# Out2 begins with the attention features; the delta rule's norm and gate run in steps beside it

**Profile.** The page is one execution under the profiler, slowest core; times in us unless marked ns, Lnnn a source line. Parts: engine busy times, 40 slices in busy tenths (PEclk is TensorE's granted clock), DMA queues, the critical chain, the costliest instruction groups (busy, mean ns, idle before and its releaser), DMA issues. The chain is left out here.

```text
span 3630.5 us, 48966 instructions
## 1 busy us (share of the span) xinstructions
PE 3219.1 (89%) x19720; PEld 2455.5 (68%) x19720; DVE 2143.0 (59%) x3268; ACT 1133.9 (31%) x1839; POOL 729.7 (20%) x623
## 2 busy tenths in 40 slices
PE   8999889998787788888887789999997898998999
PEld 8984589996232244334333238989997798998889
DVE  5599865447555555555555546446967555554554
ACT  4373444342121011110111104333444344343443
POOL 1012000005545444444444530000000000000000
PEclk9999999999999999999999999999998899998999
DMA  6544345358999999999999994553440055443344
GB/s 232 179 156 136 125 142 166 129 192 358 420 420 420 420 419 419 419 419 419 420 420 420 420 385 155 185 207 108 134 134 2 2 175 175 140 131 125 116 134 163
DMA packets 173720, 884.01 MB, mean 243 GB/s; under 512 B 24632, under 2 KB 27192, under 8 KB 106432
## 3 DMA queue, kind: packets, MB, share of 16 engines
q0 software_dynamic: 75888, 546.87, 36.4%
q1 hardware_dynamic: 97600, 334.08, 27.8%
q10 hardware_dynamic: 16, 0.02, 0.0%
HBM read 874.59 MB, written 6.31 MB: 243 GB/s over the span
## 5 line engine op out<-in xcount | busy, mean ns | idle before, releaser
L394 DVE TENSOR_TENSOR held_trailing<-weight_ring,held_leading 128x1024 fp32r<-128x1024 f32 x440 | 537.4, 1227 | 471.1 <-ACT held_leading L389 468.3
L389 ACT ACTIVATE held_leading<-weight_ring 128x1024 fp32r<-128x1024 f32 x440 | 464.0, 1058 | 751.4 <-PE lin_in_acc L560 239.9
L2592 PE MATMUL gather_banks<-one_store,gather_spread 128*128 128x512 f32 x1120 | 516.3, 606 | 148.4 <-DMA one_store<-in_peer_v,gather_index 148.4
L2747 DVE SCALAR_TENSOR_TENSOR one_store<-one_store,gather_inv_col,gather_hn 128x2048 f32<-128x2048 f32 x140 | 329.1, 2351 | 315.1 <-DMA one_store<-in_peer_u,gather_index 315.1
L2592 PEld LDWEIGHTS gather_banks<-one_store,gather_spread 128*128 128x128 f32 x1120 | 206.3, 192 | 450.6 <-issue 408.6
L2592 PE MATMUL gather_banks<-gather_expert_rows,gather_spread 128*128 128x512 f32 x896 | 412.6, 606 | 105.5 <-DMA gather_expert_rows<-in_peer_v,gather_index 105.5
L2747 DVE SCALAR_TENSOR_TENSOR gather_expert_rows<-gather_expert_rows,gather_inv_col,gather_hn 128x2048 f32<-128x2048 f32 x116 | 272.6, 2350 | 251.1 <-DMA gather_expert_rows<-in_peer_u,gather_index 251.1
L2592 PEld LDWEIGHTS gather_banks<-gather_expert_rows,gather_spread 128*128 128x128 f32 x896 | 165.1, 192 | 343.9 <-issue 311.7
L2523 POOL DMA_INDIRECT one_store<-in_peer_u,gather_index x140 | 220.3, 1573 | 430.6 <-PE gather_banks L2592 308.2
L2667 ACT ACTIVATE gather_spread<-consts,gather_coef 128x128 f32<-128x128 f32 x252 | 83.7, 392 | 657.6 <-DVE gather_coef L2685 467.3
L560 PE MATMUL lin_out_acc<-lin_out_parts,held_leading 128*128 128x256 f32 x1280 | 234.2, 286 | 12.3 <-DVE held_trailing L394 6.5
(11 more groups left out here) (734 smaller groups left out, 6398.0 us busy)
## 6 DMA issues: line engine op xcount, KB each, us to landing
weight_ring<-in_w_in SPq DMA_DIRECT2D x176, 512.0 KB, 3.5
weight_ring<-in_w_out SPq DMA_DIRECT2D x112, 512.0 KB, 3.5
weight_ring<-in_w_att SPq DMA_DIRECT2D x64, 512.0 KB, 3.9
weight_ring<-in_w_gate SPq DMA_DIRECT2D x40, 512.0 KB, 3.5
weight_ring<-in_w_key SPq DMA_DIRECT2D x32, 512.0 KB, 3.5
weight_ring<-in_w_value SPq DMA_DIRECT2D x32, 512.0 KB, 3.5
weight_ring<-in_w_query SPq DMA_DIRECT2D x32, 512.0 KB, 3.6
weight_ring<-in_w_o SPq DMA_DIRECT2D x32, 512.0 KB, 4.4
```

The source lines that it names most:

```text
L389: self.nc.scalar.activation(leading, x, ACT.Copy).then_inc(self.led, 1)
L394: return self.nc.vector.tensor_tensor(trailing, x, leading.bitcast(F32), ALU.subtract)
L2592: mm = nc.tensor.matmul(total[:, q], spread[:, turn_of[i] % spreads], row_at(n)[:, q * WIDE:(q + 1) * WIDE], start=pick == 0, stop=pick == ...
L2747: v.scalar_tensor_tensor(out=row_at(n), in0=row_at(n), scalar=inv[:, t:t + 1], in1=hn[:, t], op0=ALU.mult, op1=ALU.mult, accum_out=dots[:, ...
```

**Old kernel.**

| what | us or share |
|---|---|
| profiled execution, span | 3630.5 |
| PE busy | 3219.1 (89%) |
| DVE busy | 2143.0 (59%) |
| ACT busy | 1133.9 (31%) |
| delta rule's last PE work, 2884.98 to 2891.77 | granted clock 0.99 |
| norm: 32 sums on PE from 2894.06 | 5.89, granted clock 0.61 |
| norm: 16 transposes on PE from 2901.65 | 3.67, granted clock 0.50 |
| trailing part of one weight piece on DVE (line 394) | 1.23 |
| product's first 3.75 us on PE from 2911.85 | granted clock 0.50 |

**Computes.**

```python
def gdn_branch(q, k, v, b, a, gate, conv_w, a_log, dt_bias, out_gain):
...
    o = (o_fwd + o_bwd).transpose(0, 2, 1, 3)
    o = rms_norm_2(o, out_gain) * jax.nn.silu(gate.reshape(bsz, seq, GDN_HEADS, GDN_DV).astype(F32_2))
    return o.reshape(bsz, seq, GDN_HEADS * GDN_DV).astype(gate.dtype)

def even_layer(x, mem, rel_table, norm_g, w_in, conv_w, a_log, dt_bias, gdn_gain, dq_gain, dk_gain, lam, subln,
               mem_norm, mem_w_kv, mem_qn, mem_kn, w_out, lambda_init):
...
    y = jnp.concatenate([
        gdn_branch(gq, gk, gv, gb, ga, gg, conv_w, a_log, dt_bias, gdn_gain),
        diff_attention(dq, dk, dv, dg, rel_table, dq_gain, dk_gain, lam, subln, lambda_init),
        memory_attention(mq, mg, mem, mem_norm, mem_w_kv, mem_qn, mem_kn),
    ], axis=-1)
    return x + y @ w_out
```

**Patch.** The stage `close_delta` goes. `paired_linear`, which another product of the kernel already uses, takes the place of `linear`: it works on tiles 0 and 1 together, first with the six pieces of attention features for both tiles (12 steps), then with the four pieces of the delta rule's features, and then on tiles 2 and 3 as before. The norm and gate are cut into steps, of which one runs on each engine behind each of the first 12 pieces. The weights are laid out in the new order ahead of the launch.

```diff
--- before.py
+++ after.py
@@ -3603,61 +3603,90 @@
         delta_items(k, q, kk, k_tok, v_tok, beta, log_decay, out, spare[:, 16:32])
 
 
-def close_delta(k, y, gate, gain, x_back):
...
+class DeltaNormBeside:
+
+
+    def __init__(self, k, s, y, gate, gain, x_back):
+        self.k, self.y, self.gate, self.gain, self.x_back = k, y, gate, gain, x_back
+        n = 8 * TILES
+        self.sq, self.scale = s.sb("late_sq", [P, 2, 2, SEQ]), s.sb("late_scale", [P, n])
+        self.sums, self.rows = s.ps("late_sums", [P, WIDE])[:, 0:n], s.ps("late_rows", [P, 2, 2, SEQ])
+        self.inverse = InverseRoot(k.nc, s, n, "late")
+        self.squared, self.summed, self.inverted, self.spread, self.applied, self.opened, self.gated, self.step = (
+            s.sem(f"late_{x}") for x in ("squared", "summed", "inverted", "spread", "applied", "opened", "gated", "step"))
+
+    def ready(self, eng, j):
+        eng.wait_ge(self.gated, j + 1)
+
+    def residual_here(self, dve):
+        dve.wait_ge(self.x_back, 32)
+
+    def on_scalar(self, act):
+        nc = self.k.nc
+        yield
+        for g in range(4):
+            if g >= 2:
+                act.wait_ge(self.summed, g - 1)
+            nc.scalar.activation(self.sq[:, g % 2], self.y[:, 2 * g:2 * g + 2], ACT.Square).then_inc(self.squared, 1)
+            if g % 2 == 1:
+                yield
+        yield
+        self.inverse.on_scalar(act)
+        yield
+        for g in range(4):
+            gate = self.gate[:, 2 * g:2 * g + 2]
+            nc.scalar.activation(gate, gate, ACT.Silu).then_inc(self.opened, 1)
+            if g % 2 == 1:
+                yield
+
+    def on_tensor(self, pe):
+        nc, k = self.k.nc, self.k
+        yield from idle(2)
+        for g in range(4):
+            pe.wait_ge(self.squared, g + 1)
+            for j in range(2):
+                for t in range(TILES):
+                    at = (2 * g + j) * TILES + t
+                    mm = nc.tensor.matmul(self.sums[:, at:at + 1], self.sq[:, g % 2, j, t * P:(t + 1) * P], k.const("ones")[:, 0:1],
+                                          start=True, stop=True)
+            mm.then_inc(self.summed, 1)
+            if g % 2 == 1:
+                yield
+        yield from idle(2)
+        pe.wait_ge(self.inverted, 1)
+        for g in range(4):
+            if g >= 2:
+                pe.wait_ge(self.applied, g - 1)
+            for j in range(2):
+                for t in range(TILES):
+                    at = (2 * g + j) * TILES + t
+                    mm = nc.tensor.transpose(self.rows[:, g % 2, j, t * P:(t + 1) * P], self.scale[:, at:at + 1].to_broadcast([P, P]),
+                                             k.const("ident"))
+            mm.then_inc(self.spread, 1)
+            if g % 2 == 1:
+                yield
+
+    def on_vector(self, dve):
+        v, ch = self.k.nc.vector, Chain(dve, self.step)
+        yield from idle(3)
+        dve.wait_ge(self.summed, 4)
+        self.inverse.average(dve, ch, self.sums, P)
+        yield from idle(2)
+        self.inverse.refine(dve, ch, self.scale[:], self.inverted)
+        yield
+        for g in range(4):
+            here = slice(2 * g, 2 * g + 2)
+            dve.wait_ge(self.spread, g + 1)
+            v.scalar_tensor_tensor(out=self.y[:, here], in0=self.y[:, here], scalar=self.gain, in1=self.rows[:, g % 2],
+                                   op0=ALU.mult, op1=ALU.mult).then_inc(self.applied, 1)
+            dve.wait_ge(self.opened, g + 1)
+            dve.wait_ge(self.applied, g + 1)
+            v.tensor_tensor(self.y[:, here], self.y[:, here], self.gate[:, here], ALU.mult).then_inc(self.gated, 1)
+            if g % 2 == 1:
+                yield
+
+
+OUT2_FEATURES, OUT2_EARLY = (*range(8, 20, 2), *range(0, 8, 2)), 6
 
 
 def memory_fetch(k, at, here, key, value):
@@ -3702,10 +3731,10 @@
         features.close()
         with nc.sbuf_tensor("ev_spare", [P, 2 * DC, SEQ], F32, side="right") as spare:
             delta_rule(k, proj, ba, spare, y[:, 0:8], (x_back, [(k.x[:, h], spilled[:, h]) for h in halves]))
-        close_delta(k, y[:, 0:8], proj[:, 24:32], k.col("ev_gdn_norm"), x_back)
+        ring.hold(rest)
+        paired_linear(k, ring, y, OUT2_FEATURES, k.x, OUT2_EARLY,
+                      lambda s: DeltaNormBeside(k, s, y[:, 0:8], proj[:, 24:32], k.col("ev_gdn_norm"), x_back), ahead=2)
         inner.close()
-        ring.hold(rest)
-        linear(k, ring, y, k.x, residual=True, ahead=2)
 
 
 class OddBeside:
@@ -4222,7 +4251,7 @@
         "ssm_b": b.reshape(8 * P, 4, 2, P), "ssm_c": c.reshape(P, PAIRS, 2, 2 * GROUP_IN),
         "w_att2": pieces(np.concatenate([e[n] for n in ("dk", "dq", "mq", "dg", "mg")], axis=1)),
         "w_in2": pieces(np.concatenate([e[n] for n in ("gqkv", "gg")], axis=1)),
-        "w_dv2": pieces(e["dv"]), "ev_w_ba": e["ba"], "w_out2": pieces(one["ev_w_out_2"]),
+        "w_dv2": pieces(e["dv"]), "ev_w_ba": e["ba"], "w_out2": paired_pieces(pieces(one["ev_w_out_2"]), 4, 10, OUT2_EARLY, [at // 2 for at in OUT2_FEATURES]),
         "w_memk2": pieces(one["ev_mem_w_kv_2"][:, :WIDE]), "w_memv2": pieces(one["ev_mem_w_kv_2"][:, WIDE:]),
         "w_in3": pieces(np.concatenate([o["sq"], o["sk"], o["sv"], oq[:, :, :dk].reshape(DM, -1),
                                         oq[:, :, dk:].reshape(DM, -1), o["ckv"], o["mq"]], axis=1)),
```

**Estimate beforehand.** TensorE was taken to bound the output product. Gain 15.5 us, less 5.4 moved work and 13 waits, gives -2.9; with 3.7 us of half clock, 6 to 7 us slower: 3637 us, 8 in 10 between 3628 and 3645.

**Outcome.** About level: a run takes 0.35% more time than it did.

The changed kernel takes 3643.69 us (median of 6 runs, 3638.93 to 3648.04) against 3631.12 us before (6 runs): 12.6 us slower, a ratio of 1.0035 with a 95% interval of 1.0023 to 1.0046. The profiled execution has a span of 3639.2 us, 8.7 us over the one before.

What follows compares the result with a forecast made beforehand.

Steps and rivals of the forecast that it cites:

- the sign: Whole kernel: slightly slower (-2.9 us) before the clock term, 6 to 7 us slower with it; slower by over 0.2% had 0.44.
- the path: Delta rule's last addition, norm and gate, and output product run one after another; the stage's 15.5 us all count.
- the prices of the waits: Idle TensorE in the output product: 3.4 us at step 2, 2.2 at step 3, 3.7 each at steps 6 and 7.
- The gain of the removed stage: Norm and gate stage, from its first square to the output product's first copy: 15.5 us go.
- The moved TensorE work: 32 sums and 16 transposes in TensorE's queue during the product: 3.6 and 1.8 us at full clock, together 5.4 us.
- The clock: TensorE restarts at half clock behind each of four waits in the product: up to 7.5 us, half taken, 3.7 us.
- The other side: Product's waits overlap queued work, half of 13 us shows, clock holds: 3.6 us faster, 3627 us; over 0.2% faster 0.10.

**Why the prediction was right.**

**The outcome and its cause.** The kernel got 12.6 us slower, 3643.69 us against 3631.12 us. The main cause is the places at which the norm's steps wait: ScalarE and VectorE, which must prepare the weights of the next piece, stop for TensorE work that stands behind the present piece, so TensorE runs dry four times, 13.5 us in all, and works at half clock around the end of each, which with a slower start of the product makes 6.7 us more of lost clock than before. With the same work at other steps, so that each wait meets work two pieces back, the kernel took 3627.82 us, and the stretch that the change touches, from the delta rule's last TensorE work to the first matmul of the product that comes next, took 131.03 us instead of 150.92 us: all four waits and the half clock behind them were gone. The forecast was 3637 us, 6 to 7 us slower, with a range of 3628 to 3645: the sign, the path and the prices of the waits were right, the size came out near the range's upper end, and of its chances slower by over 0.2% had 0.44, a little less than the 0.46 for within 0.2%.

**The gain of the removed stage.** The prediction took 15.5 us off the path for the stage that goes. The time from the delta rule's last TensorE work to the product's first matmul fell from 20.08 to 4.60 us: 15.5 us. Right. It was right that all of it lay on the path: TensorE's only work in that time was the stage's own sums and transposes.

**The moved TensorE work.** The sums and transposes that now stand in TensorE's queue were priced at 5.4 us, by scaling times measured at a clock of 0.61 and 0.50 to full clock. They measured 1.84 us twice and 1.04 us twice, 5.8 us. Right within 0.4 us.

**The waits.** The four places at which TensorE would run dry were priced at 3.4, 2.2, 3.7 and 3.7 us by following the order of each queue; the trace shows 3.54, 2.33, 3.80 and 3.79 us. This is the step that decided the sign. With the early pair removed alone (squares in four buffers, the mean two steps later) the kernel took 3634.92 us, with the late pair removed alone (VectorE two pieces behind the transposes) 3637.25 us, with both 3627.82 us; the stretch became 9.0, 9.6 and 19.9 us shorter, so the two pairs add up within 1.3 us. Each engine runs its own stream and meets the others only at semaphores (the Trainium skill, Trainium Architecture — The Big Picture, section Inside one NeuronCore); the trace agrees: ScalarE stood for 9.65 us on one semaphore although the next weights needed nothing from it.

**The clock.** The prediction let the four waits cost between nothing and 7.5 us of half clock and took half, 3.7 us. They cost 1.3 to 1.6 us each, 6.0 us, and the first three pieces lost 2.6 us where the product's start had lost about 1.9 us before: 6.7 us, so this term was mis-sized. The kernel became 12.6 us slower where 6.6 us were forecast; of these 6.0 us the clock makes 3.0, the waits 0.5 and the moved work 0.4, and 2.1 lie outside the stretch, where executions differ by some us. The granted clock fell to its lower level of 1.2 GHz at each of the four waits, at two of them 0.6 and 0.2 us before TensorE worked again and at two 1.2 and 0.9 us after. The Trainium skill (TensorE: Matmul & The Clock Gate, section HAM oscillation — how this bites in real kernels) tells of a loop in which waits send the clock back each time, so that every burst starts slow; the trace agrees in part, with four falls for four waits, but two of the four bursts began at full clock and slowed only then. A row that could have set the price was there before the change: at the norm's stage, behind a gap of 2.3 us, the 32 sums ran at a clock of 0.61, after 0.99. The gap and the sums may each have their share in that.

**The other side.** The strongest case for a faster kernel was that half of the waits would be hidden under queued work. None was: the waits took 13.5 us where 13 us were priced without any overlap. A wait on the same piece leaves nothing queued behind it, since the leading and trailing parts of the next weights come after it on the very engine that waits.

**What was not the cause.** With the stage put back and the new order of tiles and features kept, the kernel took 3630.92 us against 3630.77 us: the order is free. The norm's small matmuls cost their 5.8 us and no clock of their own: with the steps moved, 16 sums or 8 transposes at a time ran inside the product at full clock.

**What to carry to other kernels.**

When work is cut into steps beside a loop in which some engines run ahead of a bound one, write down for each step which piece its wait refers to: an engine that prepares piece m + 1 may wait only for what the bound engine did two pieces back, and buffers that are reused belong into that list too. Price each wait on the same piece as the whole preparation of the next piece, plus the half clock that comes with it, here 1.3 to 1.6 us. A stage that is removed is worth its length less what its work costs the bound engine: here 15.5 us less 5.8 us. Once the waits were moved, 9.4 us of these 9.7 showed in the stretch from the delta rule's last TensorE work to the next product, and 3 us in the whole time, with an interval that is barely clear of no change (a ratio of 0.9979 to 0.9999).

**What was not expected of the hardware.**

The clock can fall after a wait is over, when TensorE is already at work again. These windows of the changed kernel (busy TensorE time is the first number behind the length, the granted clock the third from the end) show the end of the wait of 3.54 us, in which the clock fell before its end, and then the wait of 2.33 us and what follows:

```profile
2911.75:2912.38 0.63, 0.00 (x0) 0.03 (x1) 0.49 (x1) 0.63 (x1) 0.00 (x0) 0.51 0.00 0
...
2918.40:2920.73 2.33, 0.00 (x0) 0.03 (x1) 2.15 (x4) 2.01 (x4) 0.00 (x0) 1.00 0.00 0
2920.73:2921.90 1.17, 1.17 (x10) 1.17 (x11) 1.17 (x2) 1.16 (x2) 0.00 (x0) 1.00 0.47 42
2921.90:2925.40 3.50, 3.50 (x19) 3.50 (x18) 2.51 (x7) 3.50 (x6) 0.00 (x0) 0.51 0.75 248
2925.40:2930.92 5.52, 5.52 (x47) 5.52 (x47) 0.00 (x0) 2.39 (x3) 0.00 (x0) 1.00 0.38 119
```

Behind the second wait TensorE takes up work again at full clock for 1.17 us, then runs 3.50 us at 0.51 although it is busy throughout. The shortest of the four waits cost 1.6 us that way, as much as the longer ones.

Nor does a fall need a wait. In a later product TensorE runs 32 sums of squares, matmuls with a single moving column, twice, with no idle time in them; in the kernel before the half clock that comes with them lasted 3.38 and 3.36 us, in the kernel with all four waits moved 6.78 and 6.83 us; why it was longer there was not tried. TensorE's waits in that product were the same within 0.2 us, yet it took 250.8 us in the one and 255.6 us in the other: differences of some us far from a change can come from the clock and need not come from the change.
